# Turning a head's output by one-pass transposes and adding its two parts on DVE, in place of fold matmuls

## The diff under test

Before, four matmuls with the constant matrix `fold` (two stacked identities of 64) turned a half of the output and summed its hi and lo rows at once, into 64 columns per 128 queries. Now four transposes turn it without adding, into 128 columns per 128 queries. A reduction on DVE reads the bank, adds each pair of columns and writes the sum to a new SBUF buffer, `whole`; the multiplication by the reciprocal reads that buffer in place of the bank. It waits for the reciprocal and the reduction, and a further wait keeps `whole` from being written before the last head has read it. The constant `fold` is gone.

```diff
-    fold = np.concatenate([np.tile(np.eye(HD), (2, 1)), np.zeros((P, HD))], 1)
...
+        whole = st.sb("whole", [P, 2, 4, HD], at=LO_AT + 29 * KB)
...
-            def normalise(h, b, g, bank):
+            def normalise(h, b, g, bank, taken=None):
+                if taken is not None:
+                    dve.wait_ge(drained, taken)
                 dve.reciprocal(rden[:, g, :], den[:, b, g, :]).then_inc(rden_ready, 1)
-                dve.wait_ge(rden_ready, h * 2 + (g + 1))
-                dve.tensor_tensor(merged[:, 4 * g:4 * g + 4, bass.ds(h * HD + m_at, HD)],
-                                  ring[:, bank, 0:4 * HD].rearrange("p (t d) -> p t d", d=HD),
+                dve.tensor_reduce(whole[:, g, :, :], ring[:, bank, :].rearrange("p (t i d) -> p t d i", i=2, d=HD), AX_X, ALU.add).then_inc(rden_ready, 1)
+                dve.wait_ge(rden_ready, h * 4 + (2 * g + 2))
+                dve.tensor_tensor(merged[:, 4 * g:4 * g + 4, bass.ds(h * HD + m_at, HD)], whole[:, g, :, :],
                                   rden[:, g, :].unsqueeze(2).to_broadcast([P, 4, HD]), ALU.mult).then_inc(drained, 1)
...
             def fold_out(g, bank):
                 for i in range(4):
-                    mm = pe.matmul(ring[:, bank, i * HD:(i + 1) * HD], o_sb[:, g, i * P:(i + 1) * P], fold, start=True, stop=True)
+                    mm = pe.transpose(ring[:, bank, i * P:(i + 1) * P], o_sb[:, g, i * P:(i + 1) * P], ident)
                 mm.then_inc(turned, 1)
```

More of the change, by code:

```diff
@@ L63, in host_tables @@
     dil = np.where(mult > 0, np.log(np.maximum(mult, 1)) / SCALE, NEG).astype(np.float32)
-    fold = np.concatenate([np.tile(np.eye(HD), (2, 1)), np.zeros((P, HD))], 1)
-    square = np.stack([np.eye(P), np.triu(np.ones((P, P))), np.ones((P, P)), fold]).astype(np.float32)
+    square = np.stack([np.eye(P), np.triu(np.ones((P, P))), np.ones((P, P))]).astype(np.float32)
     width = np.broadcast_to(P * np.arange(TSEL + 1, NT + 1), (P, NT - TSEL)).astype(np.float32)
@@ L1396, in rotate, with attention_stage @@
                            ALU.add).then_inc(step, 1)
-def attention_stage(nc, name, head, vsplit, v_at, nh, masks, merged, m_at, ident, fold, causal, mask_load=None, staged=1,
+def attention_stage(nc, name, head, vsplit, v_at, nh, masks, merged, m_at, ident, causal, mask_load=None, staged=1,
                     v_written=None, next_head=None, next_out=None):
@@ L1696, in body @@
                             if item[1] == 1:
-                                normalise(h - 1, 1 - b, 1, n % 3)
+                                normalise(h - 1, 1 - b, 1, n % 3, nth_drained(h - 1, item))
                             else:
-                                normalise(h, b, 0, n % 3)
+                                normalise(h, b, 0, n % 3, None if first else nth_drained(h - 1, item))
                     elif item[0] == "c":
@@ L1717, in body @@
                     dve.wait_ge(turned, nth(h, ITEMS[-1]) + 1)
-                    normalise(h, b, 1, N % 3)
+                    normalise(h, b, 1, N % 3, nth_drained(h, ("f", 1)))
             for n, item in enumerate(FIRST):
@@ L3039, in trunk @@
         x = top.sb("x", [P, NT, D])
-        square = top.sb("square", [P, 4, P])
+        square = top.sb("square", [P, 3, P])
         ident = square[:, 0, :]
-        fold = square[:, 3, 0:HD]
         stats = top.sb("stats", [P, NT, 32])
@@ L3090, in trunk @@
                                       EXTRA_AT + 10 * KB)
-                        attention_stage(nc, L + "foxa", fox, vsplit, 0, 8, None, merged, 0, ident, fold, mask[:, P:2 * P],
+                        attention_stage(nc, L + "foxa", fox, vsplit, 0, 8, None, merged, 0, ident, mask[:, P:2 * P],
                                         v_written=vstored, next_head=dsa)
@@ L3094, in trunk @@
                         masks += [score[:, sel_at(t):sel_at(t + 1)] for t in range(TSEL, NT)]
-                        attention_stage(nc, L + "dsa", dsa, vsplit, D, 8, masks, merged, 512, ident, fold, None, staged=2, next_out=out_buf)
+                        attention_stage(nc, L + "dsa", dsa, vsplit, D, 8, masks, merged, 512, ident, None, staged=2, next_out=out_buf)
                 else:
@@ L3098, in trunk @@
                     masks = [sliding[:, SEQ - (t + 1) * P:SEQ] for t in range(NT)]
-                    attention_stage(nc, L + "dil", dil, vsplit, 0, 16, masks, merged, 0, ident, fold, None,
+                    attention_stage(nc, L + "dil", dil, vsplit, 0, 16, masks, merged, 0, ident, None,
                                     mask_load=(sliding[:], a["c_mask"][1]), staged=2, v_written=vstored, next_out=out_buf)
```

## The computation

```python
s = einsum('bqhd,bkhd->bhqk', q, k) * scale + bias      # bias: decay, selection or dilated windows
prob = softmax(where(visible, s, -inf))
out = einsum('bhqk,bkhd->bqhd', prob, v)
```

## Where the time went without the edit

| what | before |
|---|---|
| median of three executions | 3063.64 us (3063.26 to 3064.3) |
| span of the profiled execution | 3063.2 us |
| PE busy, share of the span | 2982.6 us, 97% |
| DVE busy | 2278.5 us, 74% |
| ACT busy | 1441.4 us, 47% |
| POOL busy | 1075.5 us, 35% |
| first to last fold of the forgetting stage | 506.9 to 632.2 us |
| first to last fold of the sparse stage | 653.4 to 772.1 us |
| first to last fold of the dilated stage | 1938.4 to 2186.6 us |
| one head of the dilated stage, from a fold to the same fold of the next head | 16.2 us (2003.40 to 2019.60) |

### Profiler output for the unedited kernel

The page is one execution under the profiler, slowest core; times in us unless marked ns, Lnnn a source line. Parts: engine busy times, 40 slices in busy tenths (PEclk is TensorE's granted clock), DMA queues, the critical chain, the costliest instruction groups (busy, mean ns, idle before and its releaser), DMA issues. The chain is left out here.

```text
span 3063.2 us, 44236 instructions
## 1 busy us (share of the span) xinstructions
PE 2982.6 (97%) x14830; PEld 2497.6 (82%) x14830; DVE 2278.5 (74%) x3685; ACT 1441.4 (47%) x3127; POOL 1075.5 (35%) x773
## 2 busy tenths in 40 slices
PE   8999999999999999999999999999998999999999
PEld 6778887978878888888888888899887888888877
DVE  6699997889378888889843331899548888889862
ACT  4484436878243333344432211888534333334431
POOL 2105545566223333311122545677323333320020
PEclk9999999999999999999999999999999999999999
DMA  5323334222314573476211334333122465266511
GB/s 190 120 61 102 97 122 109 48 56 69 131 61 149 156 156 103 143 254 194 90 47 42 107 100 138 83 68 75 49 90 91 158 158 139 83 229 225 158 56 48
DMA packets 282455, 349.07 MB, mean 114 GB/s; under 512 B 88317, under 2 KB 181293, under 8 KB 282285
## 3 DMA queue, kind: packets, MB, share of 16 engines
q1 hardware_dynamic: 262188, 289.19, 30.2%
q0 software_dynamic: 20096, 57.68, 7.2%
HBM read 268.70 MB, written 112.20 MB: 124 GB/s over the span
## 5 line engine op out<-in xcount | busy, mean ns | idle before, releaser
L2208 DVE TENSOR_SCALAR_CACHE_REDUCE k_x<-k_x,l0in_cand,l0in_want 128x384 bf16<-128x384 f32 (+1 forms) x186 | 175.0, 1003 | 1.2 <-DVE l0in_before L2203 0.2
L2671 POOL DMA_DIRECT2D acts<-k_x x88 | 49.7, 565 | 303.5 <-DVE k_x L2806 303.5
L78 PE MATMUL l1in_acc<-k_w_lo,k_hi 128*128 128x512 f32 x384 | 150.9, 393 | 2.4 <-PEq L99 2.4
L79 PE MATMUL l1in_acc<-k_w_hi,k_lo 128*128 128x512 f32 x384 | 150.1, 391 | 0.0
L80 PE MATMUL l1in_acc<-k_w_hi,k_hi 128*128 128x512 f32 x384 | 150.0, 391 | 0.0
L2574 ACT ACTIVATE k_x<-k_x 128x512 f32<-128x512 f32 x88 | 55.6, 632 | 183.8 <-DVE k_x L2792 183.8
L739 DVE TENSOR_TENSOR l1in_sq<-l1in_out 128x512 f32<-128x512 f32 x32 | 38.5, 1202 | 107.9 <-ACT l1in_out L676 107.9
L1669 DVE TENSOR_TENSOR l1dil_pt_lo<-l1dil_ring,l1dil_pt_hi 128x512 fp32r<-128x512 f32 x192 | 101.9, 553 | 4.7 <-ACT l1dil_pt_hi L1605 2.3
L1685 DVE CUSTOM_DVE_ANT_0 l1dil_s<-l1dil_s,l1mix_sliding 128x128 f32<-128x128 f32 (+7 forms) x128 | 97.3, 761 | 8.4 <-PE l1dil_s L1769 5.5
L1605 ACT ACTIVATE l1dil_pt_hi<-l1dil_ring 128x512 fp32r<-128x512 f32 x192 | 92.5, 492 | 22.7 <-PE l1dil_ring L1752 21.4
L2748 DVE TENSOR_TENSOR l0ff_w_lo<-l0ff_raw_g,l0ff_w_hi 128x512 fp32r<-128x512 f32 x63 | 75.7, 1202 | 33.2 <-ACT l0ff_w_hi L2545 33.2
(11 more groups left out here) (749 smaller groups left out, 10976.3 us busy)
## 6 DMA issues: line engine op xcount, KB each, us to landing
l_right_sums<-in_w_down POOLq DMA_DIRECT2D x24, 1408.0 KB, 10.2
acts<-k_x POOLq DMA_DIRECT2D x88, 256.0 KB, 2.3
k_raw<-in_w_in_odd SPq DMA_DIRECT2D x24, 512.0 KB, 4.0
l0ff_raw_g<-in_w_gate SPq DMA_DIRECT2D x11, 1024.0 KB, 5.5
l0ff_raw_u<-in_w_up SPq DMA_DIRECT2D x11, 1024.0 KB, 7.3
l0ff_a<-acts SPq DMA_DIRECT2D x44, 256.0 KB, 5.6
l0ff_d_one<-in_w_down SPq DMA_DIRECT2D x44, 256.0 KB, 3.4
l1ff_raw_g<-in_w_gate SPq DMA_DIRECT2D x11, 1024.0 KB, 5.4
```

What stands on the lines that cost most here:

```text
L78: pe.matmul(out, a_hi, b_lo, start=start, stop=False)
L79: pe.matmul(out, a_lo, b_hi, start=False, stop=False)
L2208: tick(dve.tensor_scalar(hits[:, cols], score[:, cols], cand[:, i:i + 1].bitcast(F32), want[:, i:i + 1], ALU.is_ge, ALU.add, accum_out=exc ...
```

## Expected

PE paced the attention stages, with DVE close behind and becoming the limit after the change. Sixteen dilated heads +17 us, eight sparse heads +5 us and the forgetting stage -1 us gave 3084 us, 8 times in 10 between 3068 and 3101.

## Timing with the edit

The edit cost 1.7% of the run time.

The changed kernel takes 3116.14 us (median of four, 3115.95 to 3117.91) where the kernel before takes 3063.45 us (median of four): slower by a factor of 1.0174 (95% interval 1.0159 to 1.0188), or 52.7 us. The span of its profiled execution is 3114.2 us, against 3063.2 us.

The account below looks back on a forecast made before the run.

Parts of the forecast that it names:

- DVE would become the limit of the attention stages: Attention stages: DVE replaces PE as the limit; a dilated head goes from 16.2 to 17.25 us, about 1.05 us more.
- the multiplication, with both operands in SBUF: DVE's multiplication in each fold: 425 ns from PSUM before, up to 0.25 us more from SBUF; 0.1 us taken.
- A row of 1202 ns: Profile row of DVE, 512 columns with both operands in SBUF; basis for up to 0.25 us more for 256 columns.
- DVE's usable idle time: Dilated stage: DVE idle 0.87 us a head, 0.35 taken as usable, the rest latency between dependent instructions.
- DVE's added time: Attention stages: reduction and dearer multiplication cost DVE 0.7 us a fold, two folds a head, so 1.4 us a head.
- The reduction: DVE's new reduction over 128x512 in each fold: 686 ns, of which 0.60 us exposed (estimate).
- PE's 0.8 us a head is otherwise lost as waiting.: Attention stages: transposes save PE 0.8 us a head, lost as waiting except for a part kept in the forgetting stage.
- The forgetting stage: Attention stage where DVE's 17.38 us idle takes the addition and PE's saving is partly kept: -1 us.
- the sparse stage: Attention stage of eight heads at 0.6 us more each, DVE having somewhat more idle time: +5 us.

## Review

### Why the prediction was wrong

The forecast was 3084 us (3068 to 3101), slower, for the reason that DVE would become the limit of the attention stages. The direction and the mechanism were right; the time was 3116.14 us, and the loss 52.7 us in place of 21.

- **The main cause.** DVE, which was nearly as full as PE, got more work than it had time for: a reduction of 0.66 us for each of 64 folds, and a multiplication that in 29 of the 64 waits for an instruction of POOL to end. With the reduction left out and the transposes kept, the kernel took 3045.44 us, 18.9 us less than the kernel before beside it. With the reduction kept and that wait removed, it took 3090.72 us. With both it takes 3116.14 us. So the reduction, with the latencies around it (some 10 us of them that run's own), turns a gain of 19 us into a loss of 26 us, and the wait adds the other 26 us. DVE's own time says the same: from the first instruction of a fold to the start of its multiplication it is 0.88 us after and 0.31 us before (means of 64), 37 us in all, and the multiplications are 35.5 us longer; of these 72 us the kernel pays 70.7 us (3116.14 - 3045.44).
- **The step that failed: the multiplication, with both operands in SBUF, was put at 0.1 us a fold more, 0.25 us at most.** It measured 0.65 us more on average in the dilated stage (1078 ns against 425), as about one of two folds waits up to 1.4 us for the POOL instruction then running and the other not at all; in all three stages 35.5 us of longer multiplications. A row of 1202 ns for 512 columns with two operands in SBUF had been read as a slower rate for each column (scaled by the columns it gives 601 ns, 0.18 us more, not 0.25). That mean hid the same wait, as the lines under this list show. With the reciprocal in PSUM, so that one operand is in SBUF, every multiplication took 0.42 us, in the midst of POOL's work too. With POOL's addition of 4.57 us cut into four, the mean fell to 693 ns and the kernel took 3101.37 us.
- The Trainium skill states this in "SBUF — State Buffer", section "Who interferes with whom": a DVE instruction with two SBUF inputs contends with a GpSimd instruction that reads SBUF, since its second input comes through the shared read interface. The traces agree: 1.80 us with two inputs in SBUF while POOL runs, 0.42 us with one. The forecast did not draw on it; it would have pointed to the timeline of POOL, which was busy for 150.70 of the 210.00 us of the dilated stretch.
- **DVE's usable idle time, put at 0.35 us a head.** It was 0.26 us: in the dilated stage DVE's idle time went from 24.1 us (270.70 - 246.57) to 20.0 us (299.70 - 279.75), over sixteen heads. That most of DVE's idle time stays was right. That it is latency between dependent instructions is not shown: of the 20.0 us only some 4.4 us stand before the multiplication, which waits for DVE's own instructions, and more before instructions that wait for PE or ACT. DVE's added time of 2.07 us a head (33.2 / 16, forecast 1.4) less 0.26 gives the measured 1.81 us a head (forecast 1.05).
- **The reduction, put at 0.60 us exposed.** It took 659 ns in itself, and lengthened a fold on DVE by 0.57 us (0.88 against 0.31 us to the start of the multiplication). With the wait for POOL gone the kernel was 26 us slower than before, some 10 us of it the run's own added wait between instructions; the forecast, with the multiplication's 0.1 us, was 21 us. So this term and the rest of the sum were near the truth.
- **"PE's 0.8 us a head is otherwise lost as waiting."** Right: with the transposes run as ordinary matmuls of two records each, 1.05 us a fold in place of 0.60, the changed kernel took 3120.71 us, 5 us more for 29 us of PE's work.
- **The forgetting stage, put at -1 us because DVE had 17.38 us idle in a stretch of 120, and the sparse stage, put at +5 us.** They became 10.4 and 13.5 us longer; with the reciprocal in PSUM, and so without the wait, it was 3.7 and 9.1 us. In the forgetting stage the multiplication waits for POOL too (981 ns on average), and while it waits it holds the bank that PE needs. With the bank signalled free by the reduction, this stage gave back 5.9 us and the kernel took 3101.00 us. Idle time in sum is no room for a wait at a given place. How the 15 us that this gave back in all divide between the bank and a shorter wait was not measured; by the lengths of the multiplications it is about 5 and 10 us (estimate).

The row of 1202 ns, in the kernel before: minimum, median and maximum of its 32 instructions in ns, two of them on DVE's timeline (start, duration), and POOL at the first of the two:

```profile
L739 DVE TENSOR_TENSOR l1in_sq<-l1in_out x32: 691/693/2515, 1654.0 to 1828.5; 128x512 f32<-128x512 f32 x32
```

```profile
1715.51 2.51 DVE L739 TENSOR_TENSOR l1in_sq<-l1in_out 128x512 f32<-128x512 f32 x1 [5.32 <-ACT l1in_out L676]
...
1719.66 0.69 DVE L739 TENSOR_TENSOR l1in_sq<-l1in_out 128x512 f32<-128x512 f32 x1 [0.92 <-ACT l1in_out L676]
```

```profile
1715.08 2.40 POOL L699 TENSOR_TENSOR k_w_lo<-k_raw,k_w_hi 128x1024 fp32r<-128x1024 f32 x1 [0.82 <-ACT k_w_hi L664]
```

Of the 32, 23 took 0.69 us, and nine took 2.50 to 2.52 us, each of them started during such an instruction of POOL. So no column was slower, and the wait for POOL could be read from the kernel before.

### What to carry to other kernels

Work moved from a full engine to one that is nearly as full is paid twice: the gain stops at the old runner-up's limit, and everything beyond its usable idle time lengthens the stage. Before a DVE operand moves from PSUM to SBUF, count how many of the instruction's operands then lie in SBUF, and look at what POOL runs at that moment: with two, the price can be the rest of POOL's instruction. A mean is no price until the shortest and the longest of its group are known: the row scaled here was 0.69 us in 23 of 32 cases and 2.5 us in nine. If both engines must run together, leave one operand in PSUM, or cut POOL's instruction into pieces.

### What the runs showed of the hardware

- A wait of DVE for POOL appears in the profile as a longer DVE instruction, not as idle time before it: 1.80 us for an instruction of 0.43 us, with 0.17 us or less of idle time ahead. Comparing the shortest with the longest of a group shows it; a mean (1078 ns) does not.
- The operand that made the difference is four numbers per partition, read over and over as a broadcast. Where these four lie, SBUF or PSUM, decides between 1.80 and 0.42 us. Where POOL is idle, two operands in SBUF cost nothing: 0.43 us, against 425 ns with one in PSUM.
- The instruction of POOL that DVE waits for does not become longer (4.57 us with a waiting multiplication, 4.59 us with one that ran beside it). One that follows it directly does: 1.46 us in place of 1.28 with the addition in four pieces, and 2.58 us (at 529.22 in the changed kernel's forgetting stage) where the same group took at most 2.41 us before.
